# The differential heads' small products moved between the chunks of the next weight units

### What does this kernel compute?

```python
def diff_attention(q, k, v, rel_bias, q_g, k_g, lam_p, subln_g, layer):
    b, s, _ = q.shape
    q = rms_norm_2(q.reshape(b, s, DA_HEADS, 2, DA_DIM), q_g)
    k = rms_norm_2(k.reshape(b, s, DA_HEADS, 2, DA_DIM), k_g)
    v = v.reshape(b, s, DA_HEADS, DA_VDIM)
    lam_init = 0.8 - 0.6 * math.exp(-0.3 * layer)
    lp = lam_p.astype(jnp.float32)
    lam = jnp.exp(jnp.sum(lp[0] * lp[1])) - jnp.exp(jnp.sum(lp[2] * lp[3])) + lam_init
    k_pos = jnp.arange(s, dtype=jnp.int32)

    def block(i, qb):
        q_pos = i * Q_BLOCK + jnp.arange(Q_BLOCK, dtype=jnp.int32)
        logits = jnp.einsum('bqhmd,bkhmd->bhmqk', qb, k,
                            preferred_element_type=jnp.float32) * (DA_DIM ** -0.5)
        bias = rel_bias[t5_bucket_2(k_pos[None, :] - q_pos[:, None])].astype(jnp.float32)
        bias = bias.reshape(Q_BLOCK, s, DA_HEADS, 2).transpose(2, 3, 0, 1)
        logits = jnp.where(chunk_mask(q_pos, k_pos), logits + bias, -jnp.inf)
        p = jax.nn.softmax(logits, axis=-1)
        a = p[:, :, 0] - lam * p[:, :, 1]
        return jnp.einsum('bhqk,bkhe->bqhe', a.astype(v.dtype), v)

    o = over_query_blocks(block, q)
    o = rms_norm_2(o, subln_g) * (1.0 - lam_init)
    return o.reshape(b, s, DA_HEADS * DA_VDIM)

def stick_breaking(q, k, v, out_g):
    b, s, _ = q.shape
```

### Which lines change?

Two helpers now do one piece each: `da_scores(k)` one score tile and `da_turn(q)` the transposes of one row tile of weights. They are called from functions that `unit_of` calls ahead of each of its eight chunks. Beside the query unit of the next head stand the last transposes and the products of the head before the last, the values' transposes, and scores 0 to 2; beside the key unit scores 3 to 7 and the output's sum; beside the value unit the two sums of the next head's queries and keys and the first three transposes of weights. The three units behind the last differential head are those of the first stick-breaking pair, and the first unit of the latent rows (`beside_common`) takes the last head's rest. The programs of ScalarE and VectorE follow the same order. In the second stick-breaking pair the values' transposes are issued behind the sums of the latent rows. In the latent heads the sum for the keys goes to a bank of its own and no longer to `misc`, and the keys' parts are made before the queries'. The number of units and their order are the same. The diff, cut to its core:

```diff
@@ -938,17 +938,11 @@
                             mm(*args, start=p == 0, stop=True).then_inc(sems["stat_full"], 1)
                             count("stat_full")
 
-                def turn_v():
+                def turn_v(begun=0):
                     take_misc("dve")
-                    if past := count("acc_freed", 0):
+                    if past := count("acc_freed", 0, lag=begun):
                         pe.wait_ge(sems["acc_freed"], past)
                     turn4(misc, [vt2[:, j * P:(j + 1) * P] for j in range(TT)], "v_turned")
-
...
+                next_unit = lambda before=None: unit_of(h_hi, h_lo, before=before)
+
+                def da_scores(k):
+                    q, m = divmod(k, 2)
+                    w = (q + 1) * P
+                    o, r = next_wide(), slice(q * P, w)
+                    three(o[:, 0:w], qh[half(m), r], ql[half(m), r], kh[half(m), 0:w], kl[half(m), 0:w],
+                          True, True, "wide_full")
+
+                def da_turn(q):
+                    pe.wait_ge(sems["p_ready"], count("p_ready"))
+                    turn4(next_wide(), [sd[:, 0, TRI[q] + j * P:TRI[q] + (j + 1) * P] for j in range(q + 1)], "wide_full")
+
+
+
+                def last_head(k):
+                    if k == 1:
+                        da_turn(TT - 1)
+                    if k == 4:
+                        weigh_values()
+
+                def beside_queries(h):
+                    def before(k):
+                        if h > 0:
+                            last_head(k)
+                        if k == 5:
+                            turn_v(1)
+                        if k == 6:
+                            pe.wait_ge(sems["hn_lo"], count("hn_lo", 2))
+                            da_scores(0)
+                            da_scores(1)
+                        if k == 7:
+                            da_scores(2)
+                    return before
+
+                def beside_keys(h):
+                    def before(k):
+                        if k == 2 and h > 0:
+                            head_sum(ONES, first=1)
+                        if k < 5:
+                            da_scores(3 + k)
+                    return before
+
+                def beside_values(h):
+                    def before(k):
+                        if k == 1 and h < HEADS_2 - 1:
+                            head_sum(HALVES)
+                        if k == 4 and h < HEADS_2 - 1:
+                            head_sum(HALVES, first=1)
+                        if k > 4:
+                            da_turn(k - 5)
+                    return before
+
+                def first_keys_sum(k):
+                    if k == 3:
+                        head_sum(HALVES, first=1)
+
+                next_unit(lambda k: pe.wait_ge(sems["h_lo"], count("h_lo")))
+                stats()
+                next_unit()
+                head_sum(HALVES)
+                next_unit(first_keys_sum)
                 for h in range(HEADS_2):
-                    unit_of(h_hi, h_lo, before=(lambda k: pe.wait_ge(sems["h_lo"], count("h_lo"))) if h == 0 else None)
-                    if h == 0:
-                        stats()
-                    unit_of(h_hi, h_lo)
-                    head_sum(HALVES)
-                    if h:
-                        turn_a()
-                    unit_of(h_hi, h_lo)
-                    head_sum(HALVES)
-                    if h:
-                        weigh_values()
-                    turn_v()
-                    pe.wait_ge(sems["hn_lo"], count("hn_lo", 2))
-                    for q in range(TT):
-                        for m in range(2):
-                            w = (q + 1) * P
-                            o, r = next_wide(), slice(q * P, w)
-                            three(o[:, 0:w], qh[half(m), r], ql[half(m), r], kh[half(m), 0:w], kl[half(m), 0:w],
-                                  True, True, "wide_full")
-                    if h:
-                        head_sum(ONES)
-                turn_a()
-                weigh_values()
-                head_sum(ONES)
+                    next_unit(beside_queries(h))
+                    next_unit(beside_keys(h))
+                    next_unit(beside_values(h))
+
+                def beside_common(k):
+                    last_head(k)
+                    if k == 5:
+                        turn_v(1)
+                next_unit(beside_common)
 
                 def sb_scores(m, j):
 
...
 
-                next_unit = lambda: unit_of(h_hi, h_lo)
-                for _ in range(3):
+                def last_sum_and_unit():
+                    head_sum(ONES, first=1)
                     next_unit()
-                sb_heads(next_unit, lambda scores: unit_of(h_hi, h_lo, before=scores), next_unit, next_unit)
+                sb_heads(last_sum_and_unit, next_unit, next_unit, next_unit)
                 next_unit()
                 head_sum(HALVES)
-                next_unit()
                 head_sum(ONES, parts=2)
+                turn_v()
 
                 def common_and_last():
                     head_sum(ONES)
...
 
+
+                    head_sum(ONES, MLA_W, squared="mla_sq")
+                    pe.wait_ge(sems["mla_sq"], count("mla_sq"))
+                    if past := count("acc_freed", lag=count.banks):
+                        pe.wait_ge(sems["acc_freed"], past)
+                    mm(bank[count.bank()][0:MLA_W, :], square[0:MLA_W, ONES, 0:MLA_W], sq[0:MLA_W, 1, :], start=True,
+                       stop=True).then_inc(sems["acc_full"], 1)
+                    count("acc_full")
+                    count.outs += 1
                     if past := count("acc_freed", lag=count.banks):
...
 
                 def norm_output(features):
                     head_rstd(features)
                     count("hn_norm")
 
-                for h in range(HEADS_2):
-                    output()
-                    head_square(tn[:, 0, :])
-                    output()
+                def da_keys():
+                    head_rstd(SUB)
+                    head_hi(kh[:], tn[:, 1, :])
+
+                def da_queries():
                     head_rstd(SUB)
                     head_hi(qh[:], tn[:, 0, :], SUB ** -0.5)
-                    head_square(tn[:, 1, :])
-                    if h:
-                        turned_a()
+
+                def da_exps(ks):
+                    for q, m in (divmod(k, 2) for k in ks):
+                        w = slice(TRI[q], TRI[q + 1])
+                        count("wide_full")
+                        count.w += 1
+                        act.wait_ge(sems["nmax_ready"], count("nmax_ready"))
+                        fn(sd[:, m, w], sd[:, m, w], ACT.Exp, bias=sm[:, m * TT + q:m * TT + q + 1],
+                           accum_out=sm[:, 8 + m * TT + q:9 + m * TT + q]).then_inc(sems["exp_done"], 1)
+                        act.wait_ge(sems["exp_done"], count("exp_done"))
+
+                def last_head():
+                    turned_a(TT - 1)
+                    turned_v()
+                    count("po_freed")
+                    square_output(1)
+
+                def sb_hi(j):
+                    dst, scale = ((qh, SUB ** -0.5), (kh, 1.0))[j]
+                    fn(dst[:], tn[:, j, :], ACT.Copy, scale=scale).then_inc(sems["hn_hi"], 1)
+                    act.wait_ge(sems["hn_hi"], count("hn_hi"))
+
+                output()
+                head_square(tn[:, 0, :])
+                output()
+                head_square(tn[:, 1, :], part=1)
+                da_queries()
+                da_keys()
+                output()
+                turned_v()
+                for h in range(HEADS_2):
+                    da_exps(range(0, 3))
                     output()
-                    head_rstd(SUB)
-                    head_hi(kh[:], tn[:, 1, :])
-                    if h:
-                        count("po_freed")
-                        square_output()
-                    turned_v()
-                    for q in range(TT):
-                        for m in range(2):
-                            w = slice(TRI[q], TRI[q + 1])
-                            count("wide_full")
-                            count.w += 1
-                            act.wait_ge(sems["nmax_ready"], count("nmax_ready"))
-                            fn(sd[:, m, w], sd[:, m, w], ACT.Exp, bias=sm[:, m * TT + q:m * TT + q + 1],
-                               accum_out=sm[:, 8 + m * TT + q:9 + m * TT + q]).then_inc(sems["exp_done"], 1)
-                            act.wait_ge(sems["exp_done"], count("exp_done"))
-                    if h:
+                    if h < HEADS_2 - 1:
+                        head_square(tn[:, 0, :])
+                    da_exps(range(3, 5))
+                    if h > 0:
                         norm_output(P)
-                turned_a()
-                count("po_freed")
-                square_output()
-                norm_output(P)
-
+                    da_exps(range(5, 8))
```

(187 more changed lines are left out.)

34 lines of the change are left out of this document (3 added, 31 removed).

### What did one profiled run look like?

One profiled execution on the slowest core, in us unless ns is written; L12 is line 12 of the kernel. 1 busy time (PEld: TensorE's weight loads), 2 busy tenths in 40 slices (PEclk: granted clock), 3 DMA queues, 4 the chain that ended last, 5 costly groups with the idle time before them and its releaser, 6 DMA issues.

```text
span 3548.2 us, 43654 instructions
## 1 busy us (share of the span) xinstructions
PE 3166.5 (89%) x13571; PEld 2479.1 (70%) x13571; DVE 1626.1 (46%) x2425; ACT 1455.8 (41%) x2128; POOL 759.2 (21%) x320
## 2 busy tenths in 40 slices
PE   7999999799997757999968978699998897879998
PEld 5788887588885545888746756488876664658887
DVE  4544544666565437565556344421125535351113
ACT  3333333433344545343344555432334455442323
POOL 1233232000002310000021212144432111214442
PEclk8999999899998878999978989799998898979999
DMA  8322222233331212333221211133332111213332
GB/s 201 96 86 78 66 86 60 76 96 96 94 90 42 74 45 83 93 93 95 65 78 36 55 48 42 30 95 93 92 88 85 48 53 33 60 29 93 94 94 77
DMA packets 486165, 269.41 MB, mean 76 GB/s; under 512 B 9418, under 2 KB 477458, under 8 KB 485620
## 3 DMA queue, kind: packets, MB, share of 16 engines
q1 hardware_dynamic: 479236, 255.85, 25.6%
q10 hardware_dynamic: 6768, 11.62, 1.0%
HBM read 264.12 MB, written 12.21 MB: 78 GB/s over the span
## 4 chain that ended last, share of the span: by engine, by line
issue 54%; PE 29%; POOL 11%; DVE 3%; ACT 2%; DMA 0%; SPq 0%; POOLq 0%; ACTq 0%; DVEq 0%
POOL s_w_lo L625 11%; PE acc L664 8%; PE acc L665 8%; PE acc L670 7%; PE acc L667 1%; PE wide L691 1%; PE misc L938 1%; PE misc L665 0%; PE misc L664 0%; PE misc L670 0%; PE wide L664 0%; DMA s_raw<-attn_w_qkv 0%; SPq L520 0%; DVE s_sc L2022 0%; POOLq L102 0%
## 5 line engine op out<-in xcount | busy, mean ns | idle before, releaser
L625 POOL TENSOR_TENSOR s_w_lo<-s_raw,s_w_hi 128x1024 fp32r<-128x1024 f32 x316 | 759.0, 2402 | 2760.3 <-ACT s_w_hi L1236 2755.2
L664 PE MATMUL acc<-s_h_hi,s_w_hi 128*128 128x512 f32 (+1 forms) x2128 | 873.5, 410 | 119.5 <-POOL s_w_lo L625 44.4
L665 PE MATMUL acc<-s_h_lo,s_w_hi 128*128 128x512 f32 (+1 forms) x2128 | 847.0, 398 | 0.0
L670 PE MATMUL acc<-s_h_hi,s_w_lo 128*128 128x512 f32 (+1 forms) x1862 | 741.3, 398 | 0.0
L664 PEld LDWEIGHTS acc<-s_h_hi,s_w_hi 128*128 128x128 f32 x2128 | 409.1, 192 | 238.2 <-issue 73.0
L1236 ACT ACTIVATE s_w_hi<-s_raw 128x1024 fp32r<-128x1024 f32 x388 | 411.7, 1061 | 387.1 <-DVE s_x L2527 210.9
L665 PEld LDWEIGHTS acc<-s_h_lo,s_w_hi 128*128 128x128 f32 x2128 | 410.5, 193 | 94.9 <-issue 7.1
L670 PEld LDWEIGHTS acc<-s_h_hi,s_w_lo 128*128 128x128 f32 x1862 | 358.6, 193 | 83.9
L664 PE MATMUL acc<-s_hid_hi,s_w_hi 128*128 128x512 f32 x752 | 297.4, 395 | 0.0
L665 PE MATMUL acc<-s_hid_lo,s_w_hi 128*128 128x512 f32 x752 | 297.3, 395 | 0.0
L670 PE MATMUL acc<-s_hid_hi,s_w_lo 128*128 128x512 f32 x658 | 260.0, 395 | 0.0
(11 more groups left out here) (395 smaller groups left out, 4875.3 us busy)
## 6 DMA issues: line engine op xcount, KB each, us to landing
s_raw<-w_ff SPq DMA_DIRECT2D x128, 512.0 KB, 4.0
s_raw<-ffn_w_up SPq DMA_DIRECT2D x96, 512.0 KB, 3.9
s_raw<-attn_w_qkv SPq DMA_DIRECT2D x72, 512.0 KB, 3.6
s_raw<-ffn_w_down SPq DMA_DIRECT2D x48, 512.0 KB, 3.9
s_raw<-w_in SPq DMA_DIRECT2D x44, 512.0 KB, 4.0
s_raw<-lru_w_in SPq DMA_DIRECT2D x16, 512.0 KB, 3.9
s_raw<-w_out SPq DMA_DIRECT2D x16, 512.0 KB, 4.0
s_raw<-attn_w_o SPq DMA_DIRECT2D x8, 512.0 KB, 4.1
```

The source lines that it names most:

```text
L625: pool.tensor_tensor(w_lo_of[w][:], raw_b[s][:], w_hi_of[w][:].bitcast(F32), ALU.subtract).then_inc(sems["unit_ready"], 1)
L664: mm(out, ahi, bhi, start=start, stop=False, **kw)
L665: mm(out, ahi, blo, start=False, stop=False, **kw)
L670: mm(out, alo, bhi, start=False, stop=stop, **kw)
```

### How fast was the old version?

| | before |
|---|---|
| median of 3 runs, us | 3552.71 (3547.65 to 3557.38) |
| the profiled execution's own time, us | 3550.04 |
| its span, us | 3548.2 |
| TensorE matmul busy | 3166.5 us (89%) |
| VectorE busy | 1626.1 us (46%) |
| ScalarE busy | 1455.8 us (41%) |
| GpSimd busy | 759.2 us (21%) |
| mean granted TensorE clock | 0.927 of full |

### What happened to the run time?

The edit hardly moved the run time (-0.24%).

| | before | changed |
|---|---|---|
| median, us (8 runs each) | 3551.27 (3547.65 to 3557.38) | 3542.29 (3541.39 to 3547.57) |
| ratio, 95% interval | | 0.9976 (0.9965 to 0.9986) |
| profiled execution's own time, us | 3550.04 | 3541.63 |
| its span, us | 3548.2 | 3539.8 |
| mean granted TensorE clock | 0.927 | 0.934 |

A forecast was written before the change was run, and what follows sets the result against it. TensorE was taken to bound the differential stage (busy 27.3 of 31 us); gains of 22 to 26 us a layer, some 50 in two, gave 3500 us, range 3470 to 3528.

The forecast's parts named there:

- 8, 12 and 4 less 2: Gains per layer in us: differential heads 8, end of that stage 12, latent heads 4, less 2 for the second stick-breaking pair.
- The idle spells and the slow clock of each head go (3.7 and 2.1 us): Differential heads: small work between chunks of the next head's units removes 3.7 us idle and 2.1 us slow clock per head.
- The products wait 2 to 3 us: Products of weights and values, at the next query unit's fifth chunk, still wait for VectorE, about 2 to 3 us.
- The heads were to give 8 us: Differential heads: after what is given back, some 2 us a head remain, 8 a layer.
- Lone scores cost 1.4 us a head: Differential heads: six of eight scores stand alone and lose the pairing of two half-height maps, about 1.4 us by column counts.
- The last head's tail shrinks from 16 to 4 us: End of the differential stage: behind three more units the bare tail shrinks from 16 us to about 4, 12 a layer.
- The second stick-breaking pair loses a filler: 2 us: Second stick-breaking pair: it loses a filler unit, minus 2 us a layer.
- The latent heads give 4 us: Latent heads: the second sum's own bank gives back at best half of 23.9 us of waits, counted as 4 a layer.
- The strongest way to the other side: Query units: products wait 5 us, clock falls, about 11 us a head lost against gains of 10, near 3565 us; slower 0.04.

### Why was the prediction wrong?

The forecast was 3500 us, 22 to 26 us less in each of two layers; the change gave 9 us in all. **The measured gain is that of the latent heads' part (the keys' sum in a bank of its own, the keys made ahead of the queries), which alone took the kernel to 3540.9 us; the interleaving of the differential heads, all of it together, gave nothing, chiefly because the products of weights and values stand in the middle of the next query unit, ahead of the time at which VectorE has the weights' low parts ready.** TensorE waits there for 3.8 to 4.0 us a head, and behind two of the three waits its products begin at half clock (0.80 us for the first matmul, 0.50 at full clock). Moving nothing but those products and the values' transposes from the fifth and sixth chunk to the last brought the kernel from 3542.3 to 3510.4 us, three quarters of the 42 us that were missing.

By stretches, against the forecast, the heads fell short by 8.5 and 10.3 us (first and second layer), the last head's tail by 5.0 and 5.7, and the second stick-breaking pair by 5.6 and 4.2. The sum was also rounded up: 8, 12 and 4 less 2 are 22 a layer, 24 if the products wait only 2 us a head, so 44 to 47 in two layers and not 50. Point by point, for one layer unless said otherwise:

- *The idle spells and the slow clock of each head go (3.7 and 2.1 us).* The waits that were meant did go: 13.4 us in the first layer for the keys' low parts and for moved scores. That the total of idle time stayed (27.2 of 31 us busy, as before) is the products' new wait.
- *The products wait 2 to 3 us.* This is the term that failed most. The wait was 3.8 to 4.0 us, and the two query units around it in the first layer's heads took 15.5 us each, against 10.3 and 11.3 once the products came later, with 0.5 and 0.6 us of waiting for the weights left: 4.2 to 5.2 us a head. The heads were to give 8 us; they cost 0.5 in the first layer and 2.3 in the second. With the products late they gave 10.8 in the first.
- *What made the wait so long had been left out.* VectorE's round from the last score to the last weight tile runs beside GpSimd, and a norm with two inputs in SBUF took 2.62 us instead of 0.75, ending only behind GpSimd's instruction on the next weights. With ScalarE's step that releases this instruction moved ahead of the last three exponentials, the norm took 0.75 us, the waits were 2.2, 3.1 and 3.0 us, about the size forecast, and the kernel took 3517.3 us, 25 less. The trace of before already had the pattern: at 1902.57 us, 0.48 us into a GpSimd instruction, a 512-column step of the weights took 2.76 us there, beside 0.75 with GpSimd idle; but TensorE's next transposes came only at 1909.48 us, so nothing waited for it. The Trainium skill, "SBUF — State Buffer", SBUF: two separate sides, calls the port pair that the two engines share an exclusive lock, which a VectorE instruction with two inputs in SBUF contends for with a GpSimd instruction that reads SBUF; the trace agrees, for the norm ended 0.55 us behind GpSimd's instruction, while an add with one input in PSUM took 0.56 us in the midst of one, as elsewhere.
- *Lone scores cost 1.4 us a head.* The direction was right and the size half of what it was: key units shrank by 2.7 us when the scores were paired again, and the kernel by 20 us. The forecast had counted the second map's columns at the pace of the full clock and left out what each lone group of three adds between two chunks: a lone score of 512 columns holds TensorE 0.89 us where a chunk of three full matmuls of 512 columns takes 0.70. An estimate from these figures: the products' wait cost about 2 us a head more than forecast and the lone scores 1.3 more, which is most of the 4 us between a head 2 us shorter, as forecast, and one 2 us longer, as measured (35.6 against 33.6).
- *The three remedies do not add up.* The later products, the earlier GpSimd instruction and the paired scores gave 32, 25 and 20 us each by itself, 77 together, where 42 were missing; pairing on top of the late products gave 3, and all three together were not run. This fits a head that is a closed round: TensorE's scores, VectorE's maxima, the exponentials, VectorE's weights, the transposes, their low parts, the products, and behind them the output and the next scores. Each of the three edits shortens or loosens the same round.
- *The last head's tail shrinks from 16 to 4 us.* Against the kernel before, the stretch from there through the first stick-breaking pair lost only 7.0 and 6.3 us, not 12: it also holds the third head's products, which waited 4.0 us, and lone scores. Given the unit beside it, the last head's rest takes 10 to 11 us less than bare in the new order (97.7 against 108.5 us in the first layer).
- *The second stick-breaking pair loses a filler: 2 us.* It took 6 to 8 us longer. Without the unit, TensorE waits for the squares of the latent rows and again for a reciprocal root, 2.9 and 0.9 us, and then runs transposes, scores, a sum and one whole unit at a mean clock of 0.68 in the first layer (16.2 us against 11.7 before). The forecast priced the waits and left out the clock behind them, although the same price had been counted for the heads. With the unit given back the pair took its old time, and the kernel 3548.3 us: the loan of the unit nets 2 to 3 us a layer and not 10.
- *The latent heads give 4 us.* They gave 4.5 and 6.2; with that part alone the kernel took 3540.9 us. No run separates the keys' own bank from their place ahead of the queries.
- *The strongest way to the other side, products that wait 5 us in the middle of the unit and a slow clock behind them, 11 us a head against gains of 10, 3565 us.* The mechanism came, with 4 us of wait and the slow clock; its price was 4.2 to 5.2 us a head, and a head ended 2 us longer than before. Its own sum, 1 us a head over eight heads, gives 8 us and not the 12 to 14 up to 3565.

Left open: why the clock behind the second pair's waits differs. With GpSimd's instruction moved ahead, the stretch between that pair's sums took 19.8 us instead of 24.6 in the first layer at the same waits, and 21.5 instead of 22.9 in the second, and no run tells why.

### What carries over to other kernels?

When small products move between the chunks of a long matmul, each wait in front of them stops the whole unit. So the place of each is read from the time at which its last input arrives, not from where a gap in TensorE's program would be filled, and here the piece with the longest chain of work ahead of it did best at the last chunk. An engine that is 60% busy (here VectorE, 19.2 of 31 us) can still set the pace when its instructions and TensorE's wait for each other in a round: then look at what stretches its instructions (here GpSimd), for shares of busy time don't show it. A filler unit that covers one gap uncovers another, and its price there includes the clock behind the gap.

### What did the runs show of the hardware?

- Two 64-row scores issued one after the other on different halves of the partitions take TensorE as long as one: 0.73 us against 0.71 for 384 columns at full clock.
- VectorE's 128 x 512 norm with two inputs in SBUF took 2.62 to 2.73 us instead of 0.75 when it began within a 128 x 1024 subtraction of GpSimd, and ended 0.55 us behind it. A 128 x 4 product with a scalar was held as well, 1.85 us instead of 0.23; a maximum over one input from SBUF was not (0.55 us).
- The clock behind a gap is not settled by the gap: in the first layer the second pair's scores and unit ran at 0.68 in the changed kernel and at 1.00 with GpSimd's instruction moved ahead, after the same waits of 2.9 and 0.9 us; in the second layer of the latter they ran at 0.77. Windows of the latter, first layer:

```profile
2002.60:2011.10 8.50, 4.65 (x10) 1.46 (x9) 1.44 (x2) 3.53 (x6) 0.19 (x1) 0.80 0.21 62
2011.10:2022.50 11.40, 11.40 (x50) 8.18 (x50) 5.55 (x9) 9.70 (x19) 0.00 (x0) 1.00 0.00 1
```
